# First modulation product: k-steps in four column groups, and a folding product per block

**Trace summary.** The page is one execution under the profiler, slowest core; times in us unless marked ns, Lnnn a source line. Parts: engine busy times, 40 slices in busy tenths (PEclk is TensorE's granted clock), DMA queues, the critical chain, the costliest instruction groups (busy, mean ns, idle before and its releaser), DMA issues. The chain is left out here.

```text
span 6468.5 us, 72815 instructions
## 1 busy us (share of the span) xinstructions
PE 5941.5 (92%) x23539; PEld 2908.6 (45%) x23539; DVE 2322.3 (36%) x5654; ACT 1188.9 (18%) x2717; POOL 1208.8 (19%) x1181
## 2 busy tenths in 40 slices
PE   7995999999999899898777999996999999999992
PEld 1553455555454466566564444443333333333330
DVE  0301568776787444344462212212111111111112
ACT  0302111111211033233352111111101011010102
POOL 0000000000000389888400000000111111111110
PEclk9997999999999999999898999998999999999996
DMA  6522433233322322222155211214867566887676
GB/s 255 172 66 60 143 116 111 87 124 117 109 87 95 105 87 84 89 81 91 39 179 191 78 65 65 78 58 165 296 230 272 181 231 241 306 317 280 241 266 260
DMA packets 314574, 990.10 MB, mean 153 GB/s; under 512 B 35080, under 2 KB 136302, under 8 KB 263182
## 3 DMA queue, kind: packets, MB, share of 16 engines
q1 hardware_dynamic: 267552, 822.72, 34.8%
q0 software_dynamic: 42544, 157.05, 8.6%
q10 hardware_dynamic: 4160, 6.91, 0.3%
HBM read 825.88 MB, written 160.71 MB: 153 GB/s over the span
## 5 line engine op out<-in xcount | busy, mean ns | idle before, releaser
L1010 PE MATMUL idx_ps<-idx_w_in_ring,idx_hT_tiles 128*128 128x440 f32 x3584 | 1348.6, 535 | 0.7 <-DMA idx_hT_tiles<-h_tiles 0.7
L2045 PE MATMUL ex_ps<-ex_w_gate_up,ex_xT 128*64 128x512 f32 x5248 | 1152.9, 595 | 37.8 <-DMA ex_w_gate_up<-in_w_gate_up_dram 35.5
L1010 PEld LDWEIGHTS idx_ps<-idx_w_in_ring,idx_hT_tiles 128*128 128x128 f32 x3584 | 674.8, 190 | 662.5 <-issue 660.3
L1678 PE MATMUL op_ps<-op_w_out,op_yT 128*128 128x512 f32 x2048 | 902.5, 595 | 11.5 <-issue 9.2
L2045 PEld LDWEIGHTS ex_ps<-ex_w_gate_up,ex_xT 128*64 128x64 f32 x5248 | 369.4, 137 | 761.5 <-issue 699.6
L1099 DVE TENSOR_SCALAR_CACHE_REDUCE idx_equal<-idx_isc,idx_threshold_bits 128x384 bf16<-128x384 f32 (+13 forms) x434 | 642.0, 1479 | 15.5
L1678 PEld LDWEIGHTS op_ps<-op_w_out,op_yT 128*128 128x128 f32 x2048 | 381.5, 190 | 454.4 <-issue 451.9
L2061 PE MATMUL ex_ps<-ex_w_down,ex_actT 128*64 128x512 f32 x2624 | 580.3, 594 | 5.2 <-issue 3.2
L2114 DVE TENSOR_TENSOR ex_gate_sig<-ex_ps,ex_sigmoid 128x256 f32<-128x256 f32 x82 | 34.8, 425 | 1107.9 <-ACT ex_sigmoid L2085 1107.9
L1231 POOL TENSOR_SCALAR att_ada_w_ring<-att_ada_w_ring,silu_c 128x512 f32<-128x512 f32 x256 | 397.5, 1562 | 37.4 <-DMA att_ada_w_ring<-in_ada_w_dram 33.0
L312 PE MATMUL in_acc<-in_w_in_ring,in_hT 128*128 128x420 f32 x1024 | 365.9, 519 | 3.1 <-DMA in_w_in_ring<-in_w_in_dram 3.1
(11 more groups left out here) (326 smaller groups left out, 5318.6 us busy)
## 6 DMA issues: line engine op xcount, KB each, us to landing
ex_w_gate_up<-in_w_gate_up_dram SPq DMA_DIRECT2D x256, 1024.0 KB, 12.6
ex_w_down<-in_w_down_dram SPq DMA_DIRECT2D x128, 1024.0 KB, 7.9
idx_hT_tiles<-h_tiles SPq DMA_DIRECT2D x114, 1024.0 KB, 5.2
att_ada_w_ring<-in_ada_w_dram POOLq DMA_DIRECT2D x128, 512.0 KB, 4.1
mod_ada_w_ring<-in_ada_w_dram SPq DMA_DIRECT2D x8, 4096.0 KB, 25.1
idx_w_in_ring<-in_w_in_dram SPq DMA_DIRECT2D x7, 3520.0 KB, 14.9
z<-idx_z_stage SPq DMA_DIRECT2D x112, 220.0 KB, 5.2
in_w_in_ring<-in_x_dram SPq DMA_DIRECT2D x16, 1024.0 KB, 7.9
```

The source lines that it names most:

```text
L1010: t=nc.tensor.matmul(ps[:, Z_BANK+j, 0:ZN2], hT[:, j, k], wz[:, cb%2, k], start=(k==0), stop=(k==KD-1))
L1678: m=nc.tensor.matmul(ps[:, n], yT[:, j, k], w[:, k, n*512:(n+1)*512], start=(k==0), stop=(k==KD-1))
L2045: m=nc.tensor.matmul(ps[g*64:(g+1)*64, GU].rearrange("p (u c) -> p u c", u=2), xT[:, j, k, h*64:(h+1)*64], w[:, :, g], start=(k==0), stop= ...
```

**Old kernel.**

- median of 3 runs: 6463.23 us (6462.46 to 6465.07)
- the profiled execution: 6470.3 us, span 6468.5 us
- TensorE busy: 5941.5 us (92%)
- VectorE, ScalarE, GpSimd busy: 36%, 18%, 19%
- mean rate of the transfers: 153 GB/s
- modulation stage: from 0 to about 132 us of the span

**Task.**

```python
c_act = jax.nn.silu(c)                                   # (1, 2048)
mod = (c_act @ ada_w[l] + ada_b[l])[:, None, :]          # ada_w: 2048 x 12288
sh1, sc1, g1, sh2, sc2, g2 = jnp.split(mod, 6, axis=-1)
h = rmsnorm(x, mix_norm_g[l]) * (1 + sc1) + sh1
z = h @ w_in[l]
...
```

**Change tried.** The stationary operand is widened: each element of silu(c) is copied 32 times by VectorE (`s32`), and k-step k writes the 32 PSUM partitions of group k%4, so that a block's product is four partial sums, each in 32 equal rows. ScalarE copies all 128 rows to SBUF, and a second product, with a column that has a one in rows 0, 32, 64 and 96, adds the four to one row in another PSUM bank. VectorE adds that to the bias row. The slots of the ring are freed by the last k-step as before; the loops of the stage are unrolled.

```diff
+        s32=sb("silu_c_wide", [128, KD, 32])
+        pick=sb("group_rows", [128, 1])
+        parts=sb("partial_rows", [128, 2, N])
+        acc=ctx.enter_context(nc.psum_tensor("mod_mod_acc", [128, 8, 512], F32))
...
+            for n in range(SLOTS, NB):
+                sp.wait_ge(summed, n-SLOTS+1)
+                sp.dma_start(w[:, n%SLOTS], w_view[:, :, n*N:(n+1)*N]).then_inc(w_loaded[n%SLOTS], 16)
+            sp.wait_ge(acc_free, NB)
...
+            for n in range(NB):
+                act.wait_ge(summed, n+1)
+                if n>=2: act.wait_ge(w_used, n-1)
+                nc.scalar.copy(parts[:, n%2], acc[:, n%4]).then_inc(copied, 1)
...
+            nc.vector.memset(pick[:], 0.0).then_inc(picked, 1)
+            dve.wait_ge(picked, 1)
+            for q in range(4): nc.vector.memset(pick[q*32:q*32+1], 1.0).then_inc(picked, 1)
...
+            nc.vector.tensor_copy(s32[:], s_col[:].rearrange("p (k o) -> p k o", o=1).to_broadcast([128, KD,
+                    32])).then_inc(widened, 1)
...
+            for n in range(NB):
+                dve.wait_ge(w_used, n+1)
+                nc.vector.tensor_tensor(row[:, n*N:(n+1)*N], acc[0:1, 4+n%4], row[:, n*N:(n+1)*N],
+                        ALU.add).then_inc(acc_free, 1)
...
-                    pe.wait_ge(acc_free, g*SLOTS+(j+1))
-                    for k in range(KD):
-                        mm=nc.tensor.matmul(acc[0:1, j], s_col[:, k:k+1], w[:, j, k], start=(k==0), stop=(k==KD-1))
-                    mm.then_inc(w_used, 1)
+            def fold(n):
+                pe.wait_ge(copied, n+1)
+                if n>=4: pe.wait_ge(acc_free, n-3)
+                nc.tensor.matmul(acc[0:1, 4+n%4], pick[:], parts[:, n%2], start=True, stop=True).then_inc(w_used, 1)
+            for n in range(NB):
+                pe.wait_ge(w_loaded[n%SLOTS], n//SLOTS*16+16)
+                if n>=4: pe.wait_ge(copied, n-3)
+                for k in range(KD):
+                    q=k%4
+                    mm=nc.tensor.matmul(acc[q*32:(q+1)*32, n%4], s32[:, k], w[:, n%SLOTS, k], start=(k<4),
+                            stop=(k>=KD-4))
+                mm.then_inc(summed, 1)
+                fold(n)
```

More of the change, by code:

```diff
@@ L65, in modulation @@
         row=sb("mod_row", [1, 2*D])
-        acc=ctx.enter_context(nc.psum_tensor("mod_mod_acc", [128, SLOTS, 512], F32))
+        s32=sb("silu_c_wide", [128, KD, 32])
+        pick=sb("group_rows", [128, 1])
+        parts=sb("partial_rows", [128, 2, N])
+        acc=ctx.enter_context(nc.psum_tensor("mod_mod_acc", [128, 8, 512], F32))
+        picked=sem("group_rows_made")
+        widened=sem("silu_c_widened")
+        summed=sem("k_steps_done")
+        copied=sem("partial_rows_copied")
         c_loaded=sem("c_loaded")
@@ L101, in _ @@
             nc.vector.tensor_tensor(s_col[:], e_col[:], c_col[:], ALU.mult).then_inc(c_step, 1)
+            dve.wait_ge(c_step, 3)
+            nc.vector.tensor_copy(s32[:], s_col[:].rearrange("p (k o) -> p k o", o=1).to_broadcast([128, KD,
+                    32])).then_inc(widened, 1)
             dve.wait_ge(b_loaded, 16)
[L103 to L108, removed]
+            for n in range(NB):
+                dve.wait_ge(w_used, n+1)
+                nc.vector.tensor_tensor(row[:, n*N:(n+1)*N], acc[0:1, 4+n%4], row[:, n*N:(n+1)*N],
+                        ALU.add).then_inc(acc_free, 1)
         @block.tensor
         def _(pe):
[L111 to L114, removed]
-                    pe.wait_ge(acc_free, g*SLOTS+(j+1))
-                    for k in range(KD):
-                        mm=nc.tensor.matmul(acc[0:1, j], s_col[:, k:k+1], w[:, j, k], start=(k==0), stop=(k==KD-1))
-                    mm.then_inc(w_used, 1)
+            pe.wait_ge(widened, 1)
+            pe.wait_ge(picked, 5)
+            def fold(n):
[11 more added lines that the diff above has]
+                fold(n)
 S=2048
```

**After the run.** Change in run time: -0.5%.

| | before | after |
|---|---|---|
| median of 6 runs each | 6464.15 us (6460.49 to 6469.98) | 6429.83 us (6426.67 to 6444.84) |
| ratio after to before | | 0.995, 95% interval 0.9938 to 0.9961 |
| span of the profiled execution | 6468.5 us | 6437.9 us |
| TensorE busy | 5941.5 us | 5888.3 us |
| first block taken up by TensorE | 17.23 us | 16.84 us |

The kernel is 34 us faster (25 to 40 by the interval). The two profiled executions, taken by themselves, differ by 30.6 us (6470.3 and 6439.67), and 29.3 of that stand in the modulation stage (129.91 less 100.58).

A forecast was written before the change was run, and what follows sets the result against it. TensorE bounds the modulation stage before, weight transfers after: landing 90.5, block 7.0, copy 0.6, fold 0.9, add 0.68, hand-overs 0.5 make 100.2, 29.7 less; minus 2 for a slow start, gain about 28, so 6435 us, range 6427 to 6446.

The forecast's parts named there:

- The mechanism: Modulation stage: four k-steps on four column groups overlap, so the transfers become the limit; gain about 28 us.
- the stage's end: Last add of the modulation stage: summed to 100.2 us against 129.9 before, with 2 us then allowed for a slow start.
- The limit and where it would go: Modulation stage: from TensorE, 13.7 us a block, to the transfers, 10.9 us; stage ends one block behind the last landing.
- The end of the transfers: Last weight landing of the stage, put at 90.5 us, as the stretch from 90 us moved only 0.2 MB.
- The products of the last block: Its 32 records after the last landing, put at 7.0 us; full overlap of four would make it 3.5.
- the experts' rate: Experts with two column groups: 5248 records in 1152.9 us, 0.22 each, taken as the pace of a block's records.
- a slow start: Last block of the stage: 2 us taken off the gain because TensorE, after idling, may run at half rate.
- The copy, the fold and the add: After the last block: ScalarE's copy to SBUF 0.6 us, the fold about 0.9, VectorE's add 0.68.
- the hand-overs: Passing work between engines at the stage's end, put at 0.5 us.
- The slower clock: TensorE idles some 4 us a block in the stage and may run at half rate afterwards; 2 us allowed.
- The strongest way to a slower kernel: Idle times keep TensorE at half rate: blocks 14.0 us plus 2.5 exposed, stage ends at 149, kernel 6483; slower 0.03.
- From the stage to the kernel: Everything behind the modulation stage only moves earlier, so the kernel gains about 28 us.

**Why the prediction was right.**

The time came out at 6429.83 us where 6435 was forecast (range 6427 to 6446). The mechanism was right. That the stage's end, forecast at 102.2 us, came within 1.6 us at 100.58 is in part luck: a reading of the last transfer that was 2.3 us short stood against a last block that was put 3.7 too long.

**The main cause** is that the change takes TensorE out of the way of the weight transfers. Before it, the 32 matmul records of a block (512 columns of the product, 16 k-steps with two records each, 4.19 MB of weights) went one by one, 0.43 us each, 13.7 us a block, while its weights came in 10.9 us at 386 GB/s. With the k-steps spread over four column groups, four records run at once, a block takes 3.64 us at the upper clock, and the transfers set the pace: blocks are taken up 10.85 us apart, and the stage's last add ends at 100.58 us instead of 129.91. Two facts show it. With all k-steps in one column group, and the rest of the change kept, blocks took 15.53 us and the last add ended at 145.37: without overlap the change is a small loss (ratio to before 1.0015, interval 1.0004 to 1.0026). And 0.79 MB more read per block cost the stage 16.7 us after the change, 13.9 of it by longer distances between the blocks, and 0.5 us before it.

**The limit and where it would go** (TensorE before, the transfers after, and a stage that ends one block behind the last landing): as forecast. One reading on the way was loose: 0.437 us a record times 32 is 14.0 us, not 13.7, as the 111.86 us contain a first stretch at half rate; VectorE's adds in the kernel before stand 13.73 us apart after the first, so 13.7 is the right pace.

**The end of the transfers**, put at 90.5 us from the 0.2 MB that the stretch from 90 us moved: this step failed. It took these bytes as moved at the full rate. In the traces the full rate does end at 90.4, but a part of the last block comes in a thin tail, at 72 GB/s from 91 to 92 us and done at about 92.2, and TensorE took the block up only at 92.80. The sum lacked 2.3 us. In the kernel with two column groups instead of four the tail ended at 93.5 and the last block was taken up at 93.97; why some bytes come late, and later in one execution than in another, is open.

**The products of the last block**, put at 7.0 us by the experts' rate with two groups (0.22 us a record), plus 2 us for a slow start: the 7.0 was mis-sized, the 2 was not. The four groups overlapped fully, so the block would have taken 3.64 us; part of it ran at the lower clock, which cost 1.70 more, and it took 5.34. The rate from the experts was that of two groups. With two groups in this stage a block took 7.06 us at the upper clock, just that rate.

**The copy, the fold and the add**, put at 0.6, 0.9 and 0.68 us: 0.59, 1.02 and 0.68. They are paid for once, at the end; in the seven other blocks they lie in the wait for the next transfer. With all k-steps in one column group copy and fold were paid for in each block (1.8 us together).

**The sum with what was measured:** 92.80 for the take-up, 5.34 for the products, 0.59, 1.02 and 0.68 for copy, fold and add, 0.15 for the hand-overs (put at 0.5) make 100.58.

**The slower clock.** That waits between blocks would bring TensorE's clock down was right, and it is those waits: with them filled by products that nothing reads, every block from the third on took 3.64 us and the stage ended 1.8 us sooner (one trace). By the Trainium skill, "TensorE: Matmul & The Clock Gate", section "HAM oscillation — how this bites in real kernels", a kernel whose short bursts of matmuls wait for transfers can run each burst at the lower clock; the trace agrees in part: the slowest block took 6.47 us, in a stretch with a granted clock of 0.58, and another 3.64, in one with 0.99.

**The strongest way to a slower kernel** had TensorE stuck at half rate with blocks of 14.0 us. That priced half rate with an overlap of two. With four, the slowest block, at half rate but for its end, took 6.47 us. With copy and fold (1.8) that is 8.3, still under 10.85, so the clock could not have turned the result. By the Trainium skill, "TensorEngine Tiling (Array Packing)", section "Key Properties", different tiles can execute weight loads and matmuls in parallel; here the weight loads of four groups come together, every 0.43 us, and a block's 32 matmul records take 3.64 us instead of 13.92.

**From the stage to the kernel.** 29.3 us were gained in the stage and 34 in the kernel's median, with an interval of 25 to 40. So 1.6 of the 5.2 us by which the kernel came out under the forecast stand in the stage; the rest isn't attributed. The later stages scatter by more than that: from the experts' first product to the final norm's first the profiled executions took 1893 to 1912 us over the eight kernels, which are all the same there. One small part doesn't look like scatter: from first to last product of the indexer's projection the trace shows 1531.3 us before and 1529.8 in the kernel before with the additional reads, but 1527.9 to 1528.1 in all six kernels with the new stage. Why is open; nothing was tried on it, and it is one trace for each kernel.

**What to carry to other kernels.**

Before giving an engine more speed, put its time per block beside the transfer's: what you gain is the difference, however far the engine goes beyond it. Here an overlap of two gained the stage 24.8 us, one of four 29.3, and the extra work of folding (1.8 us a block when exposed) is free only while there is a wait to hide it in. Past that point what is left, by these rows, is the bytes (10.85 us a block) and the 7.8 us behind the last take-up; nothing was tried on either.

**What the runs showed of the hardware.**

- Column groups of 32 columns with all 128 rows in use overlap fully for float32 operands of 512 columns: four records per 0.43 us at the upper clock, 3.64 us for 32 where one group takes 13.92. Their weight loads overlap too, four in 0.13 us where one takes 0.11.
- The overlap doesn't need neighbouring instructions to alternate. With eight records in a row on each group, the change of group showed eight loads in four steps of 0.43 us, and a block took 8.84 us instead of 13.92. So about four records of the next group ran beside the last four of the one before, although these stand ahead of them in the program.
- It is the column group that matters and not the place in PSUM, as far as the traces tell. Before the change successive blocks go to different banks but to the same group, and the loads stay one at a time, 0.43 us apart, across the start of a block (115.2 us). In the kernel whose waits are filled with products that nothing reads, the fold and the first of these products, in the same bank but in different groups, both start at 23.84 us. No kernel was built to separate the two.
- A transfer's rate falls before it is complete: the last one of the stage left 386 GB/s at about 90.4 us, moved on at 72 GB/s, and was done at 92.2.
- The stationary operand's width (1 or 32 columns) made no difference to a matmul record's spacing: 0.43 us in both.
- In the first block of each of the eight traces the profile gives a granted clock of 1.00, while the first weight loads stand 0.85 us apart, as they do elsewhere at a granted clock of 0.50 (62 to 64 us in the kernel after). There the spacing tells the rate, not the clock column.
